# Latent chunks of a diffusion trunk: where the tokens and rotary tables are loaded, and where a chunk's squares and sums are issued

## What was changed

`norm_sums` is split into ScalarE's part (`norm_sums_act`: squares and reciprocal root) and TensorE's part (`norm_sums_pe`: the sums). `latent_q` and `latent_kv` take a function `mid`; with it, chunk 3's squares and sums are issued inside the query projections of chunk 1, and chunk 4's inside the projections of chunk 3. Chunk 3's tokens go in four parts into buffers of their own (three where the modulation weights `wm` were, one where `xc2` was), chunk 4's into four others over the query weights. The rotary table of chunk 2 goes to columns 0 to 256 of `tab` and is loaded once chunk 0's table has been used; that of chunk 3 goes to columns 256 to 768. Behind the chunks, `KbT`, `Vb`, `woute2` and `OTs` are laid out in another order.

```diff
@@ -437,10 +437,17 @@
                 rs_users[N.slot] = N
 
         def norm_sums(N):
+            norm_sums_act(N)
+            norm_sums_pe(N)
+
+        def norm_sums_act(N):
             for c in range(8):
                 square_part(N, c)
+            norm_rstd(N)
+
+        def norm_sums_pe(N):
+            for c in range(8):
                 sum_part(N, c)
-            norm_rstd(N)
 
         def norm_apply(N, l, k, j, dst):
...
@@ -992,7 +999,7 @@
         tt_last, t2_last = [None, None], [None]
         plan["tt"] = 0
 
-        TABS = [(0, 0), (386, 0), (512, 1), (0, 2), (0, 3)]
+        TABS = [(0, 0), (386, 0), (0, 1), (256, 2), (0, 3)]
 
         def tables(ci, a, b):
             o, q = TABS[ci]
...
@@ -1059,7 +1066,8 @@
                 ins.then_inc(h.full, 1)
             return lin
 
-        def latent_kv(ci, N, hsrc, hoff):
+        def latent_kv(ci, N, hsrc, hoff, mid=None):
+
 
             a, b, kb = CHUNKS[ci]
             n, nk = b - a, kb - a
...
@@ -1070,6 +1078,7 @@
             tk.g.h = hold(ring(), told=False)
             hpe = hold(ring())
             tk.hp = hold(ring())
+            NM = mid() if mid is not None else None
             hv = hold(ring())
             gc = Group([h0, h1], onesb, 1.0 / 256)
             gc.h = hold(ring(), told=False)
...
@@ -1082,6 +1091,8 @@
                 sums_pe(tk.g, n)
                 lin(hpe, wkv, 512, 64)
                 swap_pe(tk, n)
+                if NM is not None:
+                    norm_sums_pe(NM)
                 room(hv)
                 for i, t in enumerate(vt):
                     o = hoff + t * 128 - a
...
@@ -1097,6 +1108,9 @@
                 square_act(gc, 0, n)
                 square_act(gc, 1, n)
                 rstd_act(tk.g, n)
+                if NM is not None:
+                    A.wait_ge(*NM.landed)
+                    norm_sums_act(NM)
                 A.wait_ge(hv.full, hv.at)
                 A.copy(Va[:, vt[0]:vt[-1] + 1, :].rearrange("p t (b d) -> p t b d", d=64)[:, :, 0:3:2, :],
                        banks[hv.b][:, 0:128 * len(vt)].rearrange("p (t b d) -> p t b d", b=2, d=64)).then_inc(hv.empty, 1)
...
@@ -1121,8 +1135,9 @@
             kv_tensor()
             kv_scalar()
             kv_vector()
-
-        def latent_q(ci, N, hsrc, hoff):
+            return NM
+
+        def latent_q(ci, N, hsrc, hoff, mid=None):
 
             a, b, kb = CHUNKS[ci]
             n = b - a
...
@@ -1211,7 +1232,7 @@
             q_tensor()
             q_scalar()
             q_vector()
-            return hx[2], hu[1][1]
+            return hx[2], hu[1][1], NM
 
 
         V.memset(Va[:, :, 64:128], 1.0).then_inc(s_ones.sem, s_ones.one())
...
@@ -1236,8 +1257,22 @@
         latent_kv(0, NW[0], hfw, 0)
         norm_apply(NW[1], 0, 0, 1, hfw[:, :, 386:772])
         mods(19, 22)
-        linq, _ = latent_q(0, NW[0], hfw, 0)
+        linq, _, _ = latent_q(0, NW[0], hfw, 0)
         mods(22, 24)
+        mem.free("wm0", "wm1", "wm2")
+
+        xq = [mem.alloc("xq%d" % i, [2, 512], F32) for i in range(3)]
+
+        def load3(i):
+            Y.dma_start(out=xq[i][:], in_=d_xc[3][:, 2 * i:2 * i + 2, :]).then_inc(ld_xc[3].sem, ld_xc[3].dma())
+
+        Y.wait_ge(mod_mm.sem, 24)
+        for i in range(3):
+            load3(i)
+        Y.wait_ge(rp_done.sem, rp_done.n)
+        Y.wait_ge(s_qb.sem, s_qb.n)
+        Y.wait_ge(s_kpe.sem, s_kpe.n)
+        tables(2, 768, 1024)
         N2 = Norm(lambda c: xc[2][:, c, :], 256)
         A.wait_ge(ld_xc[2].sem, 16)
         norm_sums(N2)
...
@@ -1245,41 +1280,50 @@
         A.wait_ge(linq.full, linq.at)
         hc[2] = hfw[:, :, 0:256]
         norm_apply(N2, 0, 0, 1, hc[2])
-        _, upq = latent_q(1, NW[1], hfw, 386)
-        mem.free("wq", "wuq", "cqn", "xc2")
-        xc[3] = mem.alloc("xc3", [8, 512], F32)
+        mem.free("xc2")
+        xq.append(mem.alloc("xq3", [2, 512], F32))
+        Y.wait_ge(n_mul.sem, N2.mul_done)
+        load3(3)
+
+        def norm3():
+            N = Norm(lambda c: xq[c // 2][:, c % 2, :], 512)
+            N.landed = (ld_xc[3].sem, 64)
+            return N
+
+        def norm4():
+            N = Norm(lambda c: xr[c // 2][:, c % 2, :], 512)
+            N.landed = (ld_xc[4].sem, 64)
+            return N
+
+        _, upq, N3 = latent_q(1, NW[1], hfw, 386, mid=norm3)
+        mem.free("wq", "wuq", "cqn")
         hc[3] = mem.alloc("hc3", [8, 512], BF16)
+        xr = [mem.alloc("xr%d" % i, [2, 512], F32) for i in range(4)]
         Y.wait_ge(upq.full, upq.at)
-        Y.wait_ge(n_mul.sem, N2.mul_done)
-        Y.dma_start(out=xc[3][:], in_=d_xc[3]).then_inc(ld_xc[3].sem, ld_xc[3].dma())
+        for i in range(4):
+            Y.dma_start(out=xr[i][:], in_=d_xc[4][:, 2 * i:2 * i + 2, :]).then_inc(ld_xc[4].sem, ld_xc[4].dma())
         Y.wait_ge(rp_done.sem, rp_done.n)
         Y.wait_ge(s_qb.sem, s_qb.n)
         tables(3, 1024, 1536)
-        tables(2, 768, 1024)
         latent_kv(2, N2, hc[2], 0)
-        N3 = Norm(lambda c: xc[3][:, c, :], 512)
-        A.wait_ge(ld_xc[3].sem, 16)
-        norm_sums(N3)
+        A.wait_ge(upq.full, upq.at)
         norm_apply(N3, 0, 0, 1, hc[3])
-        Y.wait_ge(n_mul.sem, N3.mul_done)
-        Y.dma_start(out=xc[3][:], in_=d_xc[4]).then_inc(ld_xc[4].sem, ld_xc[4].dma())
-        latent_kv(3, N3, hc[3], 0)
+        N4 = latent_kv(3, N3, hc[3], 0, mid=norm4)
         Y.wait_ge(rp_done.sem, rp_done.n)
         Y.wait_ge(s_kpe.sem, s_kpe.n)
         tables(4, 1536, 2048)
-        N4 = Norm(lambda c: xc[3][:, c, :], 512)
-        A.wait_ge(ld_xc[4].sem, 16)
-        norm_sums(N4)
         hc[4] = hfw[:, :, 0:512]
         norm_apply(N4, 0, 0, 1, hc[4])
         latent_kv(4, N4, hc[4], 0)
-        mem.free("wkv", "xc3", "hfw", "hc3", "tab", "qgf0", "qgf1", "t10", "t11", "t2")
+        mem.free("wkv", "xr0", "xr1", "xr2", "xr3", "xq0", "xq1", "xq2", "xq3", "hfw", "hc3", "tab", "qgf0", "qgf1", "t10", "t11", "t2")
 
 
         mem.free("rs0", "rs1", "rs2", "tm0", "tm1", "tm2", "sqt0", "sqt1", "sqt2", "sqt3", "rst0", "rst1", "rst2")
-        KbT = [mem.alloc("KbT%d" % i, [2, NK0], BF16) for i in range(2)]
+        KbT = [mem.alloc("KbT%d" % i, [2, NK0], BF16) for i in range(3)]
         Vb = mem.alloc("Vb", [NK0 // 128, 4, 192], BF16)
-        KbT += [mem.alloc("KbT%d" % i, [2, NK0], BF16) for i in range(2, 4)]
+        woute = mem.alloc("woute2", [8, 1024], BF16)
+        KbT.append(mem.alloc("KbT3", [2, NK0], BF16))
+        OTs = mem.alloc("OTs", [8, TS], BF16)
         kch = ttiles(NK0, 512)
         hkb = [[hold(ring(), readers=2) for m in range(4)] for _ in kch]
         hvb = [hold(ring()) for t in range(NK0 // 128)]
...
@@ -1345,11 +1389,9 @@
         kvb_scalar()
         kvb_vector()
         kvb_sync()
-        mem.free("ckvn", "wukv", "wm0", "wm1", "wm2", "sqr0", "sqr1", "sqr2", "sqr3")
-
-
-        woute = mem.alloc("woute2", [8, 1024], BF16)
-        OTs = mem.alloc("OTs", [8, TS], BF16)
+        mem.free("ckvn", "wukv", "sqr0", "sqr1", "sqr2", "sqr3")
+
+
         G.wait_ge(hvb[-1].full, hvb[-1].at)
         G.wait_ge(mod_add.sem, 24)
         G.wait_ge(rp_done.sem, rp_done.n)
```

## The computation

```python
h = rmsnorm(x, W['g_mix_norm'][l]) * (1 + sc1) + sh1
q_a, k_a, v_a, cq, ckv, kpe = jnp.split(h @ w_in, SPLIT_E, axis=-1)
q_a = rmsnorm(q_a.reshape(B, T, N_HEADS_A, HEAD_DIM), g_qn)
k_a = rmsnorm(k_a.reshape(B, T, N_KV_A, HEAD_DIM), g_kn)
q_b = (rmsnorm(cq, g_cq) @ w_uq).reshape(B, T, N_HEADS_B, QK_NOPE + QK_ROPE)
ckv = rmsnorm(ckv, g_ckv)
...
q_a = apply_rope(q_a, cos_a, sin_a)
k_a = apply_rope(k_a, cos_a, sin_a)
q_b_pe = apply_rope(q_b_pe, cos_b, sin_b)
kpe = apply_rope(kpe[:, :, None, :], cos_b, sin_b)[:, :, 0, :]
...
kv = (ckv_all @ w_ukv).reshape(B, tk, N_HEADS_B, QK_NOPE + V_DIM_B)
```

## Baseline

| what | before |
|---|---|
| time, median of 3 runs | 1462.11 us (1458.96 to 1471.76) |
| profiled execution: its time | 1461.46 us |
| profiled execution: span of the slowest core | 1460.3 us (cores: 1451.3 to 1460.3) |
| TensorE matmul busy | 1258.8 us (86%) |
| ScalarE busy | 796.9 us (55%) |
| VectorE busy | 704.1 us (48%) |
| chain that ended last: PE, DVE, DMA, issue | 76%, 7%, 7%, 6% |
| stretch 251 to 280 us: PE busy, granted clock | 16.30 us, 0.68 |
| stretch 280 to 305 us | 18.30 us, 0.77 |
| stretch 305 to 330 us | 19.00 us, 0.70 |
| stretch 476 to 520 us (attention) | 39.13 us, 1.00 |

### One profiled run, no edit

One profiled execution on the slowest core, in us unless ns is written; L12 is line 12 of the kernel. 1 busy time (PEld: TensorE's weight loads), 2 busy tenths in 40 slices (PEclk: granted clock), 3 DMA queues, 4 the chain that ended last, 5 costly groups with the idle time before them and its releaser, 6 DMA issues.

```text
span 1460.3 us, 24783 instructions; the slowest of 8 cores (1451.3 to 1460.3 us)
## 1 busy us (share of the span) xinstructions
PE 1258.8 (86%) x7479; PEld 619.1 (42%) x7479; DVE 704.1 (48%) x1257; ACT 796.9 (55%) x1308; POOL 80.1 (5%) x145
## 2 busy tenths in 40 slices
PE   2755777669999899799999999988699898999996
PEld 1323343222222333345555555545233255666542
DVE  0435575455332233357666631157755547666432
ACT  2534565558999899765333321174767647444211
POOL 1040010000000000010111000000000000110000
PEclk7865898779999999989999999999655598999998
DMA  9995330405000000094988453550000001994002
GB/s 184 213 167 99 88 45 1 158 30 94 1 1 1 1 1 1 1 154 71 149 141 143 78 92 61 98 102 1 1 1 2 1 1 25 166 159 72 1 30 87
DMA packets 27722, 99.37 MB, mean 68 GB/s; under 512 B 4624, under 2 KB 8112, under 8 KB 26064
## 3 DMA queue, kind: packets, MB, share of 16 engines
q0 software_dynamic: 19568, 74.76, 31.4%
q1 hardware_dynamic: 8032, 23.02, 5.1%
HBM read 165.37 MB, written 5.83 MB: 117 GB/s over the span
## 4 chain that ended last, share of the span: by engine, by line
PE 76%; DVE 7%; DMA 7%; issue 6%; ACT 2%; POOL 1%; DVEq 0%; SPq 0%; ACTq 0%; POOLq 0%
PE ps L1479 24%; PE ps L779 14%; PE ps L791 12%; PE ps L1559 12%; PE ps L971 4%; PE ps L1057 3%; DMA wkv<-w_kv 3%; DMA xTs<-xc 2%; PE ps L423 1%; PE ps L1659 1%; PE ps L1298 1%; DMA wm<-w_mod 1%; POOL sqw L535 1%; DVE ot L854 1%; PE ps L1028 1%
## 5 line engine op out<-in xcount | busy, mean ns | idle before, releaser
L817 ACT ACTIVATE pt<-ps 128x772 bf16<-128x772 f32 (+7 forms) x496 | 353.1, 742 | 80.3 <-PE ps L791 71.0
L1479 PE MATMUL ps<-h2s,wup 128*128 128x387 bf16 (+3 forms) x1408 | 200.4, 300 | 0.0
L1494 ACT ACTIVATE ct<-ps,consts 128x512 f32<-128x512 f32 (+2 forms) x132 | 88.6, 673 | 188.5 <-PE ps L1479 165.6
L1479 PE MATMUL ps<-h2p,wup 128*128 128x512 bf16 x704 | 164.4, 387 | 7.3 <-DMA wup<-w_up_r 2.7
L1479 PEld LDWEIGHTS ps<-h2s,wup 128*128 128x128 bf16 x1408 | 135.5, 97 | 59.3
L1519 DVE SCALAR_TENSOR_TENSOR ct<-ps,consts,ct 128x510 f32<-128x510 f32 (+3 forms) x132 | 81.4, 617 | 102.9 <-ACT ct L1494 101.4
L850 DVE COPY rt<-ps 64x386 f32<-64x386 f32 (+1 forms) x24 | 14.5, 606 | 199.1 <-PE ps L779 199.0
L1479 PEld LDWEIGHTS ps<-h2p,wup 128*128 128x128 bf16 x704 | 69.1, 99 | 89.1 <-issue 16.4
L1559 PE MATMUL ps<-actT,wdn 128*128 128x386 bf16 (+1 forms) x528 | 99.2, 343 | 0.0
L1522 DVE SCALAR_TENSOR_TENSOR ct<-ps,consts,ct 128x510 f32<-128x510 f32 (+3 forms) x132 | 81.5, 617 | 14.5 <-DVE ct L1519 0.9
L791 PE MATMUL ps<-QbT,KbT 96*128 96x386 bf16 x320 | 77.9, 324 | 11.9 <-issue 4.8
(11 more groups left out here) (222 smaller groups left out, 1677.8 us busy)
## 6 DMA issues: line engine op xcount, KB each, us to landing
wup<-w_up_r POOLq DMA_DIRECT2D x44, 512.0 KB, 7.2
wmx<-w_mod POOLq DMA_DIRECT2D x24, 512.0 KB, 6.9
wm<-w_mod POOLq DMA_DIRECT2D x19, 512.0 KB, 7.9
wdn<-w_down_r POOLq DMA_DIRECT2D x8, 704.0 KB, 7.5
wdx<-w_down_r POOLq DMA_DIRECT2D x8, 704.0 KB, 18.1
woute<-w_out_e POOLq DMA_DIRECT2D x2, 2048.0 KB, 20.0
xc<-xc SPq DMA_DIRECT2D x2, 2048.0 KB, 8.8
xTs<-xc SPq DMA_DIRECT2D x2, 1544.0 KB, 26.3
```

What stands on the lines that cost most here:

```text
L817: A.activation(pt[t % 6][:nk, :, a:b], ps[:nk, h.b:h.b + 2, a:b], AF.Exp, scale=un["scale"]).then_inc(h.empty, 1)
L1479: ins = T.matmul(banks[h.b][:, 0:c1 - c0], wup[q % 4][:, kc, w0:w0 + 128], U["h"][:, kc, c0:c1], start=(kc == 0), stop=(kc == 7))
L1494: A.activation(ct[i % 4][:, 0:v1 - v0], banks[hg.b][:, s_:s_ + v1 - v0], AF.Identity, bias=cb[:, jj:jj + 1], scale=cw[:, jj, 1:2]).then_in ...
```

## Timing with the edit

The edit saved 0.78% of the run time.

| what | before | after |
|---|---|---|
| median of 10 runs | 1462.74 us (lowest 1458.96) | 1450.07 us (lowest 1447.75) |
| ratio | | 0.9922, 95% interval 0.9901 to 0.9944 |
| profiled execution: its time | 1461.46 us | 1458.22 us |
| core 7: span | 1460.3 us | 1448.5 us |
| core 7: start of chunk 0's up-projections to start of attention | 140.92 us | 128.01 us |

The kernel is about 12 us (0.8%) faster. The profiled execution of after is one of two in ten near 1458 to 1459 us; in it cores 2 and 3, with granted clocks of 0.885 and 0.878, took 1457.2 and 1454.7 us against 1441.7 to 1448.5 us on the other six (0.886 to 0.903). So core 7, which was the slowest of before, is read in both traces.

What follows compares the result with a forecast made beforehand. The stretch was taken as bound by latency, not by one engine. Savings of 9.8 us at chunk 3 and 0.9 us at chunk 4 make 10.7 us, plus under 1 us for the clock: 1451 us, range 1446 to 1457.

Steps and rivals of the forecast that it cites:

- The main cause: Ahead of chunk 3's projections: early table and sums moved ahead shrink 16.7 us to about 4 us; net 9.8 us saved.
- The idle left ahead of chunk 3: Before chunk 3's projections: about 4 us remain for reciprocal root, two ckvn products, first scaling and first activation.
- The sums inside the query projections: ScalarE's squares (4.27 us) enter chunk 1's query projections; idle of 3.39 us hides part, 2.9 us stay on the path.
- Chunk 4: Ahead of chunk 4: 9.7 us leave, 4.2 us return before chunk 3's value products, 4.6 us stay exposed; net 0.9 us saved.
- The clock: TensorE, low-clocked around the gaps: less idle should lift its clock, adding under 1 us of saving.
- The late load: Late token load blocks ScalarE inside the query projections; 4.3 us of squares exposed twice, 1466 us; chance of slower 0.02.

## Review

### Why the prediction was right

The forecast was 1451 us (1446 to 1457) and 10.7 us saved; measured were 1450.07 us and a saving of 12.7 us by the medians, 11.4 us by the ratio 0.9922 of 1462.74. The stretch that the change acts on shrank by 12.9 us on core 7 and by 10.9 us by the medians of the eight cores. The mechanism was the one forecast; two terms of the sum were off in opposite directions, and that the time was met within 1 us owes something to that.

**The main cause.** The forecast was that chunk 3's projections waited for two things, chunk 2's late rotary table and chunk 3's own late sums, and that both had to go. They meet at VectorE's scaling of chunk 3. One chain is the token load, squares, sums (TensorE's) and reciprocal root of chunk 3; on core 7 it was through at 273.63 us of the span before:

```profile
273.00 0.63 ACT L434 ACTIVATE rs<-rs 128x512 f32<-128x512 f32 x1
```

The other is chunk 2's rotary table, which landed at 274.35 us. VectorE works in order; it stood 12.20 us at chunk 2's rotation, then did that rotation and the two products that scale the compressed keys (`ckvn`), and came to chunk 3's scaling at 278.77 us. So at the scaling the table's chain was the later by 5.1 us. Taking only the sums' chain away can then give nothing, and taking only the table's away at most these 5.1 us. That is what was measured. The time from chunk 2's first projection to chunk 3's was 21.25 us (median of the eight cores) and is 11.10 us after; with the early table alone it was 17.81 us and the kernel 5.6 us faster; with early tokens and sums but the late table it was 22.74 us and the kernel as slow as before (ratio 1.0003). Both together gave 11.4 us by the ratio, about twice the sum of the parts. On core 7 the steps are 22.31, 17.93 with the early table, 15.13 with the early tokens too, and 10.89 with the sums inside the query projections: 4.4, 2.8 and 4.2 us. TensorE's clock is not the cause: in the stretch of 140.92 us that became 128.01 us its busy time fell by 3.11 us only.

The Trainium skill, "Perfetto Trace Analysis", section "Tensor Engine Instruction (MATMUL, LD_WEIGHTS)", says of the execution queues that "ACT/DVE/GPSIMD are strict FIFO". The trace agrees: chunk 3's scaling needed nothing of the table, its root was ready at 273.63 us, and it started at 278.77 us, right behind chunk 2's last operation.

**The idle left ahead of chunk 3, forecast as 4 us, was 5.26 us** on core 7, and 4.63 to 5.97 us over the eight. It was thought to be a root, two `ckvn` products, a scaling and an activation; the rotations ahead of them were left out. It is VectorE's backlog: the rotation of chunk 1's queries ends at 265.37 us, chunk 2's rotation and its two `ckvn` products follow, and only at 269.64 does the scaling start, although chunk 3's root was done at 258.24 us:

```profile
257.61 0.63 ACT L434 ACTIVATE rs<-rs 128x512 f32<-128x512 f32 x1
263.06 2.31 DVE L1229 TENSOR_TENSOR QbT<-t,t 32x386 bf16<-32x386 f32 x4
269.64 5.21 DVE L461 TENSOR_TENSOR tm<-xq,rs 128x512 f32<-128x512 f32 x8
```

**The sums inside the query projections, forecast to leave 2.9 us on the path, left 0 to 1.3 us.** This is the term that was mis-sized most, and it more than made up for the one above. From the end of chunk 1's last query sum to chunk 2's projections TensorE took 9.84 us before and 9.84 us after on core 7, with 4 us more work in it. Four cores of after show 9.84 or 9.85, two 11.13, and cores 2 and 3, of lower clock, 10.65 and 10.99; before it was 9.73 to 10.09. With chunk 3's sums put back behind chunk 2, chunk 2's projections started only 0.5 us earlier. The stretches of core 7 show how. Idle and up-projections before:

```profile
248.40:251.75 3.35, 0.00 (x0) 0.03 (x1) 1.67 (x3) 1.11 (x2) 0.00 (x0) 0.75 0.01 2
251.75:258.20 6.45, 6.45 (x24) 3.18 (x25) 2.71 (x5) 3.24 (x7) 0.00 (x0) 0.60 0.01 3
```

and sums and up-projections after:

```profile
250.65:256.54 5.89, 3.78 (x10) 0.86 (x10) 1.67 (x3) 5.26 (x10) 0.00 (x0) 0.71 0.02 4
256.54:260.49 3.95, 3.95 (x25) 2.33 (x25) 2.07 (x4) 3.49 (x7) 0.00 (x0) 1.00 0.00 0
```

Before, TensorE stood idle for 3.35 us and then ran the up-projections at a granted clock of 0.60, mostly at 1.2 GHz, in 6.45 us. After, the sums fill that idle, and the up-projections run at 1.00, which is 2.4 GHz, in 3.95 us. The sums were paid for by the idle and by the clock. The Trainium skill, "TensorE: Matmul & The Clock Gate", section "Part 1: The HAM clock gate (the "warmup" mystery)", says that "the default state is throttled, and activity releases the throttle"; the granted clocks of these two stretches agree. The prediction named the slow clock of just these up-projections, but counted the idle alone as cover for the sums, and gave the clock under 1 us in all.

**Chunk 4, forecast as 0.9 us saved, was 0.8 us** on core 7 (24.90 to 24.13 us from chunk 3's start to chunk 4's; 25.73 to 24.15 by the medians). Inside chunk 3's projections the sums push the value products from 12.78 to 17.03 us behind the chunk's start, the 4.2 us forecast, and leave 4.72 us of idle, where 4.6 were forecast. With these sums put back behind chunk 3 the kernel took 0.9929 of before against 0.9922, and chunk 4 started 1.0 us later behind chunk 3 by the medians of the cores: this part of the change is worth about 1 us, and the measured times do not separate it from nothing.

**The clock, forecast to give under 1 us besides,** gave more in one place and nothing in another. In the up-projections it gave 2.5 us on core 7 (6.61 to 4.12 us), which is counted above as cover for the sums. From chunk 4's projections to the key and value products the time fell from 21.09 to 20.43 us on core 7, but its median grew from 19.68 to 20.46: seven cores of before took 19.51 to 19.93 us and all eight of after 20.02 to 21.07. So some of what was won ahead of chunk 4 was lost behind it; why stays open.

**The late load** that could have made the kernel slower did not occur: ScalarE went from the last query root to chunk 3's squares at 251.91 us without a wait, and into chunk 4's squares at 283.81 us as well (core 7; the other seven cores show no wait there either).

### What to carry to other kernels

When an idle engine waits for a value that two chains feed, look at when each chain arrives at the operation where they meet, and not at when its load lands. Here the table landed 0.7 us behind the sums' root, but its chain arrived 5.1 us later; so taking away the sums alone gave nothing, the table alone about half of the gain at most, and both together more than the sum. In an engine that works in order, a load that a small early operation needs holds everything behind it; issuing the table one stage sooner took no buffer here, since it went into columns that an earlier table had left. Work moved into an idle gap of TensorE may cost less than its own time, where it keeps the clock up for what follows (0.60 became 1.00 here, on four cores of eight); work moved ahead of something that is itself on the path gains only the idle around it.

### What the runs showed of the hardware

Chunk 1's 24 up-projection matmuls of 386 columns took from 4.12 to 6.87 us in these runs, by the clock they met (1.00 and 0.60 at core 7 after and before). In the three kernels that leave the gap ahead of them empty they took 6.47 to 6.87 us on 23 of 24 cores and 5.78 us on one; in the three that fill it with the sums, never above 5.3 us.

The clock can differ inside a die. In the profiled execution after, chunk 2's first 24 projections took 2.78 us on cores 0 and 1 and 3.32 us on cores 2 and 3; over that group the granted clock was 1.00 on cores 0 and 1 and 0.81 on cores 2 and 3. All four are on one die.
